# Second attention: shared key and value column tiles, 20 column tiles in place of 22

### What does this kernel compute?

```python
SWA_HEADS, SWA_KV_HEADS, FOX_HEADS, MLSTM_HEADS, HEAD_DIM = 8, 2, 4, 4, 64

def _layer(x, norm1, w_in, ...):
    h = _rms(x, norm1)
    z = h @ w_in
    (aq, ak, av, bq, bk, bv, bf, cq, ck, cv, ci, cf, co) = _split_in_proj(z)
    aq = _rope(_rms(aq.reshape(B, S, SWA_HEADS, HEAD_DIM), swa_q_norm), pos)
    ak = _rope(_rms(ak.reshape(B, S, SWA_KV_HEADS, HEAD_DIM), swa_k_norm), pos)
    ya = _swa_attention(aq, ak, av.reshape(B, S, SWA_KV_HEADS, HEAD_DIM), swa_sinks)
    ...
    yb = _fox_attention(bq, bk, bv, log_f)
    ...
    yc = (og * hc).reshape(B, S, MLSTM_W)
    x = x + jnp.concatenate([ya, yb, yc], axis=-1) @ w_out
    u = _rms(x, norm2) @ w_ff1
    return x + jnp.square(jax.nn.relu(u)) @ w_ff2

def _swa_attention(q, k, v, sinks):
    G = SWA_HEADS // SWA_KV_HEADS        # 4 query heads read one key-value head
    qb = q.reshape(B, nb, QBLK, SWA_KV_HEADS, G, HEAD_DIM)
    kb, vb = band(k), band(v)            # this block of 128 tokens and the one before
    s = jnp.einsum('bnqhgd,bnkhd->bnhgqk', qb, kb) / math.sqrt(HEAD_DIM)
    s = jnp.where(allowed, s, -jnp.inf)
    m = jnp.maximum(jnp.max(s, axis=-1, keepdims=True), sink)
    p = jnp.exp(s - m)
    p = p / (jnp.sum(p, axis=-1, keepdims=True) + jnp.exp(sink - m))
    o = jnp.einsum('bnhgqk,bnkhd->bnqhgd', p, vb)
```

### What was edited?

The four query tiles of the window attention now pair head n with head n + 4, one of each key-value head. One tile of keys and one of values, with both key-value heads side by side, serve all four. The first item still projects four tiles, the second (`SWA_MORE`) only two tiles of queries; it copies the normed and rotated keys (VectorE) and gets its own copy of the turned values (ScalarE) from the first item's. The layers' column tiles are 20 and their chunks 10, in place of 22 that are multiplied in 12 chunks; a chunk may now span two items, and the forgetting attention's chunks hold no doubled tile. The rows of the output weights and the sinks are put in the new order on the host. The quota of fill is 5 and 4 steps in turn in place of 5, and the scratch of the gates moves from the values to `rowb`.

```diff
@@ -397,17 +380,13 @@
             out.append(tile_pair(column_tile(wo, (n * P, P)), column_tile(wo, ((n + 1) * P, P))))
     for l in range(DEPTH):
         w, wo, w1, w2 = x["w_in_2"][l], x["w_out_2"][l], x["w_ff1_2"][l], x["w_ff2_2"][l]
-        for m, kind in enumerate(ITEMS):
-            i = m % 2
-            if kind == SWA:
-                key, value = (C2_AK + i * 64, 64), (C2_AV + i * 64, 64)
-                tiles = [[(C2_AQ + i * 256, P)], [(C2_AQ + i * 256 + P, P)], [key, key], [value, value]]
-            elif kind == FOX:
-                tiles = [[(c + i * P, P)] for c in (C2_BQ, C2_BK, C2_BV, C2_BV)]
-            else:
-                tiles = [[(c + i * P, P)] for c in (C2_CQ, C2_CK, C2_CV, C2_CO)]
-            a, b, c, e = (column_tile(w, *cols) for cols in tiles)
-            t += [tile_pair(a, b), tile_pair(c, e)]
+        heads = [[(C2_AQ + 64 * n, 64), (C2_AQ + 64 * (n + 4), 64)] for n in range(4)]
+        cols = heads[0:2] + [[(C2_AK, P)], [(C2_AV, P)]] + heads[2:4]
+        cols += [[(c + i * P, P)] for i in range(2) for c in (C2_CQ, C2_CK, C2_CV, C2_CO)]
+        cols += [[(c + i * P, P)] for i in range(2) for c in (C2_BQ, C2_BK, C2_BV)]
+        tiles = [column_tile(w, *c) for c in cols]
+        t += [tile_pair(tiles[n], tiles[n + 1]) for n in range(0, len(tiles), 2)]
+        wo = np.concatenate([wo[0:512].reshape(2, 4, 64, D_MODEL).transpose(1, 0, 2, 3).reshape(512, D_MODEL), wo[512:]])
         for n in range(0, KT, 2):
             o.append(tile_pair(column_tile(wo, (n * P, P)), column_tile(wo, ((n + 1) * P, P))))
         for i in range(FF_PANELS):
@@ -2400,21 +2379,21 @@
 
 
 
-SWA, FOX, MLSTM = range(3)
-ITEMS = (SWA, SWA, MLSTM, MLSTM, FOX, FOX)
+SWA, SWA_MORE, FOX, MLSTM = range(4)
+ITEMS = (SWA, SWA_MORE, MLSTM, MLSTM, FOX, FOX)
 ITEM_TILES = (2, 2, 1, 1, 1, 1)
 TILES = sum(ITEM_TILES)
 UNITS = TILES * NTOK
 TILE_ITEM = [m for m in range(len(ITEMS)) for _ in range(ITEM_TILES[m])]
 FIRST_TILE = [sum(ITEM_TILES[:m]) for m in range(len(ITEMS) + 1)]
 FIRST_UNIT = [NTOK * x for x in FIRST_TILE]
-RAW = {SWA: 4, FOX: 3, MLSTM: 4}
-NN = {SWA: 3, FOX: 2, MLSTM: 2}
-NORM = {SWA: 3, FOX: 2, MLSTM: 0}
-ROTATED = {SWA: 3, FOX: 0, MLSTM: 0}
-ROW = {SWA: 0, FOX: 2, MLSTM: 2}
+RAW = {SWA: 4, SWA_MORE: 2, FOX: 3, MLSTM: 4}
+NN = {SWA: 3, SWA_MORE: 3, FOX: 2, MLSTM: 2}
+NORM = {SWA: 3, SWA_MORE: 2, FOX: 2, MLSTM: 0}
+ROTATED = {SWA: 3, SWA_MORE: 2, FOX: 0, MLSTM: 0}
+ROW = {SWA: 0, SWA_MORE: 0, FOX: 2, MLSTM: 2}
 ML0 = FIRST_TILE[ITEMS.index(MLSTM)]
-OUT_TILE = [T if ITEMS[TILE_ITEM[T]] == SWA else {FOX: 4, MLSTM: 6}[ITEMS[TILE_ITEM[T]]] + TILE_ITEM[T] % 2 for T in range(TILES)]
+OUT_TILE = [T if ITEMS[TILE_ITEM[T]] in (SWA, SWA_MORE) else {FOX: 4, MLSTM: 6}[ITEMS[TILE_ITEM[T]]] + TILE_ITEM[T] % 2 for T in range(TILES)]
 
 
 def from_mlstm(T):
@@ -2428,12 +2407,15 @@
 
 
 TILE_AT = {mj: x for x, mj in enumerate((m, j) for m in range(len(ITEMS)) for j in range(RAW[ITEMS[m]]))}
-AHEAD, QUOTA = 16, 5
+CHUNKS2 = len(TILE_AT) // 2
+AHEAD, QUOTA = 16, (5, 4)
 
 
 def step_unit(g):
 
-    return (g - RAW[ITEMS[0]] * KT - AHEAD) // QUOTA
+    g -= RAW[ITEMS[0]] * KT + AHEAD
+    pair, rest = divmod(g, sum(QUOTA))
+    return 2 * pair + int(rest >= QUOTA[0])
 
 
 def att2_schedule():
@@ -2445,11 +2427,6 @@
     for m in range(1, len(ITEMS)):
         kind = ITEMS[m]
         free = FIRST_UNIT[m - 1]
-        for c in range(2):
-            q = 2 * m + c
-            before = TILE_AT[(q - 1) // 2, 2 * ((q - 1) % 2)] * KT
-            if q > 3:
-                put(step_unit(before), "split", m, c)
         for j in range(RAW[kind]):
             raw = step_unit((TILE_AT[m, j] + 1) * KT - 1) + 1
             raw = max(raw, -1)
@@ -2458,14 +2435,18 @@
                 norm = max(raw + 2, free - 1)
                 put(raw + 1, "sum", m, j)
                 put(norm, "norm", m, j)
-                if kind == SWA:
+                if ROTATED[kind]:
                     put(norm + 1, "mix", m, j)
             elif j < NN[kind]:
                 put(max(raw + 1, free - 1), "norm", m, j)
             elif j == NN[kind]:
                 put(max(raw + 1, free), "turn", m, j)
+        if kind == SWA_MORE:
+            put(norm + 2, "norm", m, 2)
         for h in range(ROW[kind]):
             put(free + h, "row", m, h)
+    for q in range(4, CHUNKS2):
+        put(step_unit(2 * (q - 1) * KT), "split", q // 2, q % 2)
     return due
 
 
@@ -2494,7 +2475,7 @@
 
 
 def attention2_stream(k, l, w):
-    return ItemStream(k, 2, len(ITEMS), w, l)
+    return Stream(k, 2, CHUNKS2 // 2, w, l)
 
 
 def attention2_phase(k, st, following, pB, cb, col, yS, wsp):
@@ -2521,7 +2502,7 @@
 
     def keys(kind, n):
 
-        return list(range(max(0, n - 1), n + 1)) if kind == SWA else list(range(n + 1))
+        return list(range(max(0, n - 1), n + 1)) if ROTATED[kind] else list(range(n + 1))
 
     def exps_to(u):
 
@@ -2552,7 +2533,7 @@
         room = Carve(cb[:, 0:CB_CAUS], F32)
         O, hsq, yt = room(2, NTOK, P), room(SEQ), room(SEQ)
         norm_in = Norm(k, [rq[:, t // 4, t % 4] for t in range(KT)], lambda t: pB[:, PB_N1 + t:PB_N1 + t + 1])
-        gates = AttentionGates(k, wsp, vtm[:, 0].rearrange("p c n -> p (c n)"), vtm[:, 1].rearrange("p c n -> p (c n)"),
+        gates = AttentionGates(k, wsp, vtm[:, 0].rearrange("p c n -> p (c n)"), rowb[:, 1, 0],
                                pB[:, PB_GB:PB_GB + NGATE], cb, col)
 
         def queryv(m, n):
@@ -2571,7 +2552,7 @@
         def weights(u):
 
             T, m, kind, n = unit(u)
-            at = 258 if kind == SWA else 0
+            at = 258 if ROTATED[kind] else 0
             return Sm[:, u % 2, :, at:at + len(keys(kind, n)) * P]
 
         with nc.Block() as block:
@@ -2581,10 +2562,10 @@
 
             @block.sync
             def _(sp):
-                def refill(m, c):
-                    st.taken(sp, m, c)
-                    if m + 1 < len(ITEMS):
-                        st.load(sp, m + 1, c)
+                def refill(i, c):
+                    st.taken(sp, i, c)
+                    if i + 1 < st.N:
+                        st.load(sp, i + 1, c)
                     else:
                         following.load(sp, 0, c)
 
@@ -2602,7 +2583,7 @@
                 refill(1, 1)
                 for u in range(-1, UNITS):
                     for m, j in due(u, "norm"):
-                        if ITEMS[m] == SWA:
+                        if j < ROTATED[ITEMS[m]]:
                             swap(m, j)
                     for mc in due(u, "split"):
                         refill(*mc)
@@ -2614,11 +2595,12 @@
                 def gemm(m, at=0):
                     for j in range(at, RAW[ITEMS[m]]):
                         t = TILE_AT[m, j]
-                        if j % 2 == 0:
-                            st.ready(pe, m, j // 2)
+                        q = t // 2
+                        if t % 2 == 0:
+                            st.ready(pe, q // 2, q % 2)
                         if t >= 2:
                             pe.wait_ge(raw_ready, t - 1)
-                        for last in st.product(pe, B[GB + t % 2], j // 2, j % 2, k.hT):
+                        for last in st.product(pe, B[GB + t % 2], q % 2, t % 2, k.hT):
                             if last is None:
                                 yield
                         last.then_inc(g_ready, 1)
@@ -2679,7 +2661,7 @@
                     T, m, kind, n = unit(u)
                     ks = keys(kind, n)
                     if u == FIRST_UNIT[m]:
-                        pe.wait_ge(vtm_ready, m + 1)
+                        pe.wait_ge(vtm_ready, max(2, m + 1))
                     pe.wait_ge(at_ready, u + 1)
                     if u > 0:
                         pe.wait_ge(scaled, 2 * u)
@@ -2738,7 +2720,7 @@
                         turn_v(*mj)
                     if n == out_turn(T - 1):
                         turn_out(T - 1)
-                    some(fill, QUOTA)
+                    some(fill, QUOTA[u % 2])
                 values(UNITS - 1)
                 drain(fill)
                 turn_out(TILES - 1)
@@ -2786,6 +2768,9 @@
                     act.wait_ge(x_ready, X_AT["turn", m, j] + 1)
                     if m >= 2:
                         act.wait_ge(pv_ready, FIRST_UNIT[m - 1])
+                    if m == 0:
+                        act.activation(vtm[:, 1], B[XB].rearrange("p (c n) -> p c n", n=P), ACT.Copy).then_inc(vtm_ready, 1)
+                        act.wait_ge(vtm_ready, 1)
                     act.activation(vtm[:, m % 2], B[XB].rearrange("p (c n) -> p c n", n=P), ACT.Copy).then_inc(x_taken, 1)
                     act.wait_ge(x_taken, X_AT["turn", m, j] + 1)
                     act.sem_inc(vtm_ready, 1)
@@ -2797,7 +2782,7 @@
                     s = sc[:, p]
                     act.wait_ge(sm_ready, softmax_to(u))
                     for h in range(2):
```

(10 more changed lines are left out.)

### What does the profiler show before the change?

One profiled execution on the slowest core, in us unless ns is written; L12 is line 12 of the kernel. 1 busy time (PEld: TensorE's weight loads), 2 busy tenths in 40 slices (PEclk: granted clock), 3 DMA queues, 4 the chain that ended last, 5 costly groups with the idle time before them and its releaser, 6 DMA issues. The chain is left out here.

```text
span 3262.2 us, 55312 instructions
## 1 busy us (share of the span) xinstructions
PE 3072.3 (94%) x22358; PEld 2422.4 (74%) x22358; DVE 1718.0 (53%) x2542; ACT 1468.2 (45%) x2855; POOL 417.7 (13%) x276
## 2 busy tenths in 40 slices
PE   6999989999998999899998989999999999899998
PEld 4777767777777777777776857777888677678887
DVE  5777733666346777625665344544433454443333
ACT  4455532556334555424564245644333456543332
POOL 1544410000013544300000100010000100010000
PEclk9999999999999999999999999989999999899999
DMA  3212112221221211022121221112222221022222
GB/s 129 73 61 69 50 60 92 70 67 44 97 89 66 79 60 64 24 103 82 58 78 65 103 75 62 52 52 91 103 90 93 75 85 52 14 103 90 102 91 78
DMA packets 40685, 244.07 MB, mean 75 GB/s; under 512 B 6545, under 2 KB 7185, under 8 KB 14353
## 3 DMA queue, kind: packets, MB, share of 16 engines
q1 hardware_dynamic: 40464, 240.99, 21.3%
HBM read 233.56 MB, written 2.16 MB: 72 GB/s over the span
## 5 line engine op out<-in xcount | busy, mean ns | idle before, releaser
L309 PE MATMUL bank<-hT,ws 128*128 128x512 f32 x2144 | 893.0, 417 | 53.2 <-DVE hT L521 25.8
L313 PE MATMUL bank<-hT,ws 128*128 128x512 f32 x2144 | 846.0, 395 | 0.2 <-issue 0.2
L312 PE MATMUL bank<-hT,ws 128*128 128x512 f32 x2144 | 845.5, 394 | 0.2 <-issue 0.2
L309 PEld LDWEIGHTS bank<-hT,ws 128*128 128x128 f32 x2144 | 409.0, 191 | 148.0 <-issue 63.9
L266 DVE TENSOR_TENSOR ws<-raw,ws 128x2048 fp32r<-128x2048 f32 x164 | 376.8, 2298 | 232.7 <-ACT ws L260 229.6
L260 ACT ACTIVATE ws<-raw 128x2048 fp32r<-128x2048 f32 x176 | 336.5, 1912 | 333.6 <-PE bank L309 211.2
L313 PEld LDWEIGHTS bank<-hT,ws 128*128 128x128 f32 x2144 | 407.4, 190 | 90.9 <-issue 1.0
L312 PEld LDWEIGHTS bank<-hT,ws 128*128 128x128 f32 x2144 | 409.4, 191 | 71.0 <-issue 1.4
L938 PE MATMUL bank<-uS,ws 128*128 128x512 f32 x512 | 201.8, 394 | 0.0
L942 PE MATMUL bank<-uS,ws 128*128 128x512 f32 x512 | 201.2, 393 | 0.0
L941 PE MATMUL bank<-uS,ws 128*128 128x512 f32 x512 | 200.3, 391 | 0.0
(11 more groups left out here) (359 smaller groups left out, 4934.1 us busy)
## 6 DMA issues: line engine op xcount, KB each, us to landing
raw<-in_w_ff SPq DMA_DIRECT2D x64, 1024.0 KB, 4.9
raw<-in_w_delta SPq DMA_DIRECT2D x32, 1024.0 KB, 5.0
raw<-in_w_diff SPq DMA_DIRECT2D x32, 1024.0 KB, 4.9
raw<-in_w_att SPq DMA_DIRECT2D x24, 1024.0 KB, 5.0
raw<-in_w_merge_a SPq DMA_DIRECT2D x16, 1024.0 KB, 4.9
raw<-in_w_merge_b SPq DMA_DIRECT2D x16, 1024.0 KB, 4.9
raw<-in_w_out SPq DMA_DIRECT2D x16, 1024.0 KB, 5.0
rows<-sum_rows SPq DMA_DIRECT2D x16, 512.0 KB, 5.9
```

Of the source, the lines that this page charges most:

```text
L309: first = pe.matmul(out, hi, x[:, 0, k], start=(begin and k == steps[0]), stop=False)
L312: pe.matmul(out, hi, x[:, 1, k], start=False, stop=False)
L313: last = pe.matmul(out, lo, x[:, 0, k], start=False, stop=(end and k == steps[-1]))
```

### How fast was the old version?

| what | value |
|---|---|
| median of 3 runs | 3265.77 us (3261.43 to 3268.79) |
| the profiled execution, its time | 3263.92 us |
| its span | 3262.2 us |
| PE busy | 3072.3 us, 94% |
| DVE (VectorE) busy | 1718.0 us, 53% |
| ACT (ScalarE) busy | 1468.2 us, 45% |
| POOL (GpSimd) busy | 417.7 us, 13% |
| second attention of the second layer | about 2577 to 2862 us |

### What did the forecast say?

TensorE was taken to set the time through most of the second attention. 25.4 us of its work, less 4 for uncovered softmax waits, plus 2 for the keys' wait, gave about 23 us, so 3243 us, range 3227 to 3256.

### Did it help?

The kernel now needs 1.3% less time.

The changed kernel takes 3222.5 us (median of 4 runs, 3219.3 to 3224.2) against 3266.0 us before: 43.5 us less, a ratio of 0.9867 with a 95% interval of 0.9853 to 0.9882. The forecast was 3243 us, and 3227 us was the low end of its range.

A forecast was written before the change was run, and what follows sets the result against it.

The forecast's parts named there:

- two column tiles are worth 48 matmuls a layer: Projection in the second attention: two tiles fewer are 48 matmuls a layer, 0.228 us each, worth 10.9 us.
- One head sum and one turn of values: TensorE's queue, second attention: one key head sum (1.1 us) and one turn of values (0.7 us) dropped a layer.
- off the path: ScalarE and VectorE lose two weight splits a layer, a norm, a rotation; ScalarE's added copy possibly waits about 0.6 us.
- a possible 8 us a layer in the tail: Before the last item's stretch: without the keys' wait the clock may not fall, saving some 8 us a layer more.
- The 4 us taken off for softmax waits: Between attention units: fill shrinks from 15 to 13.5 matmuls, uncovering softmax waits; 4 us taken off in two layers.
- The 2 us for the wait for the last item's keys: Last item's keys are normed one unit earlier, so the 3.03 us wait should shrink: 2 us for both layers.
- the opposite possibility: Without the last keys' wait the clock may not fall there; some 8 us a layer more saved.
- The way to the other side: Tail: fourth bare unit lengthens half clock, units bound by softmax; some 12 us a layer come back, 3268 us.

### Why was the prediction right in direction and wrong in size?

The kernel became 43.5 us faster, 3266.0 to 3222.5 us, and the forecast was 23 us, outside whose range (3227 to 3256) the result lies. Main cause: half of the gain is the 96 matmuls that left TensorE's queue, 21.6 us. The other half is 16 us that went with the second item's own keys and values (3.6 us of it other TensorE work, the rest mostly idle time) and about 6 us from the way the shorter projection is spread, which is not clear of noise. The work was forecast; the idle time that went with the keys and values, and the clock, were not.

The traces show what these pieces consist of. The second attention goes through 32 units of 128 query tokens; the fill is the projection matmuls put in behind each unit, and units near the end without any are the bare ones. The table is of the stretches from the scores (query times key) of unit 0 to those of unit 31, both layers together, one execution of each kernel. Lost to the clock is the length of each 2 us times one less the granted clock in it.

| kernel | length, us | TensorE idle, us | lost to the clock, us |
|---|---|---|---|
| before | 418.7 | 35.8 | 27.3 |
| keys and values shared, the 48 matmuls a layer put back | 405.3 | 25.9 | 27.3 |
| changed, but 5 steps of fill in every unit | 382.2 | 30.3 | 22.1 |
| changed | 375.0 | 32.6 | 13.3 |

So of the 43.7 us between the first and the last line 25.4 us are the work that was forecast, 1.4 us are three matmuls of the output projection a layer that moved behind unit 31, 3.2 us are idle time, and the 13.7 us that are left agree with the 14.0 us less that the clock takes.

1. That TensorE bounds the stage and that two column tiles are worth 48 matmuls a layer at 0.228 us each, 21.9 us in both layers, was right. With keys and values shared but the 48 matmuls a layer put back, and the schedule as before, the kernel took 0.9951 of the time before (16 us less); with the same quota of 5 steps and without those matmuls it took 0.9885. The difference is 21.6 us. That it agrees so well is in part luck: by the table, 4.4 us more idle time and some 5 us less of lost clock came with it.
2. One head sum and one turn of values, 1.8 us a layer, were right as work: both are gone from the trace.
3. The step that failed: the work of those keys and values on ScalarE, and their use of the scratch bank, was put "off the path" and priced at nothing. It had a price in the trace of the kernel before. In unit 5 of each second attention the values of the second item were turned into the one scratch bank, and the output of the first tile had to be turned into the same bank right behind. TensorE idled 2.25 us until ScalarE, in the order of its queue, had copied the values out, and the granted clock was 0.57 over the 4 us behind it. With keys and values shared but the 48 matmuls a layer put back, the stretch around it (the scores of unit 3 to those of unit 7) went from 28.8 to 21.7 us a layer, 7.1 us, of which only 1.8 us is TensorE work; 3.55 us are waits and 1.7 us is the clock. When only the turn of the values was added to that kernel again, the wait of 2.25 us came back and the ratio rose by 0.0026, 8.5 us in both layers, 4.3 us a layer for 0.6 us of transposes. A further 1.5 us a layer of waiting in unit 21 (2.28 us before, 0.78 us with the matmuls put back) went with it; one weight split fewer stands in ScalarE's queue there, but that this is the reason was not tried by itself. With the head sum of 1.1 us and the waits of 0.25 and 1.05 us that also stayed away, these make 3.9 us a layer, about the other half of the 16 us.
4. The clock was the second term at nothing: it stood outside the sum, as a possible 8 us a layer in the tail. About half of the 14 us that it took less lies ahead of the tail, where the kernel before lost 3.4 us a layer behind waits in units 5, 9 and 21 and the changed one lost none.
5. The 4 us taken off for softmax waits that the shorter fill would uncover were right in sign and near in size: the waits for the exponentials rose from 3.5 to 8.6 us in both layers together. They were outweighed by the waits that went away in other units, so that all idle time between the scores of units 0 and 31 went down, from 17.9 us in each layer to 15.8 us in layer 1 and 16.9 us in layer 2. How the fill is spread was not priced. With 5 steps in every unit the changed kernel took 0.9885 in place of 0.9867 of the time before, 5.9 us more (the intervals overlap), with six bare units in place of four; by the table it does not idle longer, but loses 8.8 us more to the clock.
6. The 2 us for the wait for the last item's keys: that wait of 3.0 us is gone, and with it the stretch of 21 us at half clock, as hoped. But a wait of 4.7 us in unit 26 took its place, where the turn of the last item's values and the turn of an output now fall together, with 3 to 4 us at half clock behind it in layer 2 and 6 to 7 us around its end in layer 1. A second stretch at half clock, 10 us in layer 1 and 7 us in layer 2, stands at the end of the bare units. From the scores of unit 26 to those of unit 31 it is 33.1 and 32.4 us where it was 35.3, and 12 matmuls fewer, 2.7 us at full clock, run in it. So beyond the work the tail gave next to nothing.
7. That idle time sets off the long fall was shown on the kernel before: with 13 matmuls of no use placed in the wait for the last keys, the clock of the 21 us went from 0.52 to 0.84 and the kernel took 0.9988 (0.9978 to 0.9997) of its time. From the scores of unit 28 to those of unit 31 it is worth 2.7 and 2.9 us, less than the 8 us that I named as the opposite possibility, because at full clock the bare units wait for the softmax and for the first output weights. By the Trainium skill, page "TensorE: Matmul & The Clock Gate", section "Terms", the penalty of throttled time is about that time times one less the clock ratio; an estimate by it for 21 us at half clock is 10.5 us. What came back in this run is less, and the measurement decides: over the 21 us in layer 2 the clock lost fell from 10.1 to 3.4 us, and 2.9 us came of it, as 3.6 us went into new waits.
8. The way to the other side, a fourth bare unit that lengthens the half clock and gives 12 us a layer back, did not come about: the fourth bare unit is there, but from the scores of unit 27 to those of unit 31 it is 30.3 and 29.6 us where it was 28.5.

The sum by measured pieces: 16.0 (keys and values shared, no matmul fewer), 21.6 (the matmuls), 5.9 (the spread of 5 and 4), together 43.5 us. They must add up, as each is the step from one ratio to the next. The first is known to some 5 us, the other two to some 8. What each piece owes to chance is not settled below that: behind waits of 1.4 to 2.3 us the clock fell in some units and not in others from run to run and from layer to layer.

### What carries over to other kernels?

When a tile of work goes, price not only its matmuls but also its place in every shared scratch bank and in-order queue: look in the trace for waits that name its copies, and add the clock that falls behind them. Where a bank is handed back by another engine, two uses of it in one turn of the pipeline cost a round trip, here 4.3 us for 0.6 us of work; put them in different turns. If the background work shrinks, try to thin it evenly rather than let it end early (here 5.9 us, not clear of noise); and do not price a stretch at half clock by its length, but by what its units wait for once the clock is full.

### What did the runs show of the hardware?

The wait of 2.25 us in unit 5, in a stage that is otherwise full, came with three to four microseconds at the lower level of the clock (1.2 of 2.4 GHz) from about its end on, in all three kernels that had it and in both layers. With that wait, the clock and the turn of values itself, the way from one scores to the next grew by 4.2 to 4.5 us, of which 1.5 to 1.7 us is the clock. But the length of a wait alone does not decide. The wait of 2.28 us in unit 21 of the kernel before was followed by such a fall in layer 1 and by none in layer 2. These are the windows of the 4 us behind it, first of layer 1, then of layer 2; the granted clock is the third number from the end:

```profile
2096.00:2100.00 4.00, 4.00 (x19) 3.91 (x20) 2.89 (x11) 2.15 (x5) 0.00 (x0) 0.57 0.71 250
2776.70:2780.70 4.00, 3.98 (x26) 3.62 (x27) 3.13 (x13) 3.26 (x9) 0.00 (x0) 1.00 0.71 258
```

Waits of 1.8 to 1.9 us went both ways too: in unit 9 the same wait of 1.93 us came with a turn of 9.1 us in one layer and of 10.6 us in the other in the kernel before. And 13 matmuls whose results nobody reads made a kernel faster by 0.0012 of its time (0.0003 to 0.0022).
